# Zero fill moved from a feed-forward to an attention and cut to a quarter, result rows stored from a buffer of their own

## The chip, the core and the metric

One core of a Trainium2 chip. The metric is the device time of one launch in microseconds, the median of several runs. TensorE multiplies, VectorE (DVE) and ScalarE (ACT) work on tiles, GpSimd (POOL) issues indirect DMAs, SyncE (SP) issues most of the plain ones. A DMA is put into a queue by the engine that issues it and raises a semaphore by 16 when it has landed.

## The reference

Two transformer blocks on one sequence of 256 tokens and 1024 features, in float32, each of two layers: attention mixers, feed-forwards, a gated convolution. The last step of the second block is a mixture of experts, and only there the changed memory is used:

```python
logits = (xt @ w_router).astype(jnp.float32) + b_router.astype(jnp.float32)
top_logit, top_e = lax.top_k(logits, TOP_K)          # 2 of 8 experts for each token
top_w = jax.nn.softmax(top_logit, axis=-1)
...
h = jax.nn.silu(xb @ w_gate[e]) * (xb @ w_up[e])     # for the tokens of expert e
return (h @ w_down[e]) * w[:, None].astype(h.dtype)  # and summed over a token's two experts
```

## The kernel before, in words

The kernel is a chain of stages (`build`). Each stage is a block with one instruction stream per engine; the engines meet at its end. Weights come through a ring of three chunks in SBUF (1 MB, or 1.4 MB for down projections). SP loads chunk c + 3 when the engines have done with chunk c (`refill`). In the stages with split weights ScalarE rounds half a chunk to a high part (L888, L1910), VectorE subtracts it to get the low part (L891, L1956), and TensorE makes three products for each pair of tiles (L898 to L900, L1812 to L1814).

Order of the stages around the change: first projections and `product_stage`; the first attention (`attention_stage` from `even_mixer`, in which SP and GpSimd have no work); the out projection `out_stage`; the first feed-forward `wide_ffn_stage` (512 tokens); later stages; `route_stage`; `expert_stage`; `combine_stage`.

In `wide_ffn_stage` the hidden features go in two halves of 11 tiles j. For each j ScalarE, in this order, does the SiLU of tile j - 2, splits the gate weights, makes the middle tap of tile j - 1, splits the up weights. At j == 2 it then calls `clear_slots`, which issues two DMAs from a constant tile of zeros: over all of `in_rows` (10 x 256 rows of 4 KB in device memory) and of `out_rows` (9 x 256 rows), in pieces of 1 KB.

`route_stage` finds each token's two experts and its rank among an expert's tokens. The slot number is (e + 1) * 256 + rank. VectorE makes the numbers in a chain of small steps, each waiting for the one before (`vstep.step`). GpSimd scatters the 256 token rows twice, to `in_rows` (L2084), after the zero fill has landed. Behind this VectorE keeps the largest count of an expert's tokens in `most` (L2134), copies transposed weights from TensorE (L2136) and, after eight products of TensorE (L2072), broadcast weights (L2139).

`expert_stage` has two bodies. If no expert has more than 128 tokens, each engine runs the `own_` one, which is the case here; otherwise the `dense_` one, where every expert takes all tokens. In the `own_` body SP loads, for each expert e, 15 weight chunks, and after the fourth it calls `exchange`: it loads the rows of a later expert from `in_rows` and stores the result of the last one:

```python
sp.wait_ge(*m.out_copied.at(2 * e + 2))
sp.dma_start(slot_rows(m.out_rows.ap(), e), s.out).then_inc(m.out_rows_stored.sem, 16)
```

`s.out` is `m.h[:, :, TOK:TOK + P]`: eight pieces of 128 features (512 bytes) with gaps in each partition. ScalarE fills it from PSUM (`take_out`, L1875) in the next expert, after the earlier store has landed. After the last expert SP stores once more (L1650) and waits for the landing (L1651). `combine_stage` then gathers each token's two result rows by the same slot numbers (L1982), weighs them and adds them to the output.

Of the kernel before, what the change touches and what calls it, by code (L numbers as in the profile page):

```python
# [14 lines left out]
P = 128  # L15
# [94 lines left out]
class Machine:  # L110


    def __init__(self, nc, stack, dram):
        self.nc, self.dram = nc, dram

        def sb(name, shape):
            return stack.enter_context(nc.sbuf_tensor(name, shape, F32))
# [10 lines left out]
        self.mod = sb("mod", [P, 96, 2])  # L128
        self.small = sb("small", [P, 96])
        self.slots = stack.enter_context(nc.sbuf_tensor("slots", [P, 4], mybir.dt.int32))  # L130
        self.choice = sb("choice", [P, 4])
        self.silu = sb("silu_c_rows", [P, KT, 32])
        self.most = stack.enter_context(nc.sbuf_tensor("most", [P, 1], mybir.dt.int32))
# [88 lines left out]
        self.rpb_rows = nc.dram_tensor("rpb_rows", (64, 56, P), F32, kind="Internal")  # L222
        self.dist_rows = nc.dram_tensor("dist_rows", (P, 8, 512), F32, kind="Internal")
        self.in_rows = nc.dram_tensor("in_rows", (NE + 2, TOK, D), F32, kind="Internal")
        self.out_rows = nc.dram_tensor("out_rows", (NE + 1, TOK, D), F32, kind="Internal")
        self.landed = [signal(f"chunk_landed{i}") for i in range(RING)]
        self.ada_landed = [signal(f"ada_landed{i}") for i in range(ADA_SLOTS)]
        self.vstep = Chain(stack.enter_context(nc.semaphore("vector_step")))
# [435 lines left out]
                i += 1  # L664


def attention_stage(m, steps, blocks, scalar_at=None, vector_at=None):


    nc = m.nc  # L670
# [26 lines left out]
    ended = {j + LAG + 2: o for o, j in last.items()}  # L697

    with nc.Block(no_gpsimd_drain=True) as block:

        @block.tensor
        def _(pe):
# [421 lines left out]
def wide_ffn_stage(m, layer, gate, gain, offset):  # L1124
# [19 lines left out]
    with nc.Block(no_gpsimd_drain=True) as block:  # L1144
# [48 lines left out]
        @block.scalar  # L1193
        def _(act):
            def high(u, width):
                if u % 2 == 0:
                    m.wait_chunk(act, u // 2)
                if u >= UNITS:
                    act.wait_ge(*m.unit_done.at(u - UNITS + 1))
                s.width = width  # L1200
                s.high(act, u).then_inc(m.weights_high.sem, 1)

            def middle_tap(j):
                act.wait_ge(*m.unit_done.at(gate_unit(j) + 1))
                if j >= SWIGLUS:
                    act.wait_ge(*m.hidden_ready.at(j - SWIGLUS + 1))
                act.activation(conv(j), gate_bank(j)[:, :], ACT.Identity, bias=shift(j),
                               scale=tap(j, 1)).then_inc(m.conv_mid.sem, 1)

            def silu(j):  # L1210
                act.wait_ge(*m.conv_ready.at(j + 1))
                act.activation(gated(j), conv(j), ACT.Silu).then_inc(m.silu_ready.sem, 1)

            def square(k):
                act.wait_ge(*m.down_added.at(KT + k + 1))
                square_tile(m, act, k, TT)

            norm_root(m, act, TT)
            for half in range(2):
                first = half * ET  # L1220
                for j in range(first, first + ET):
                    if j >= first + 2:
                        silu(j - 2)
                    high(gate_unit(j), D)
                    if j >= first + 1:
                        middle_tap(j - 1)
                    high(gate_unit(j) + 1, D)
                    if j == 0:
                        for k in range(KT):
                            norm_high(m, act, s, k, TT, offset)  # L1230
                    if j == 2:
                        clear_slots(m, act)
                silu(first + ET - 2)
                high(down_unit(half * KT), FE)
                middle_tap(first + ET - 1)
                high(down_unit(half * KT) + 1, FE)
                silu(first + ET - 1)
                if half:
                    load_root_table(m, act)
                    act.wait_ge(*m.hidden_ready.at(FT))  # L1240
                for k in range(2, KT):
                    high(down_unit(half * KT) + k, FE)
                    if half and k >= 3:
                        square(k - 3)
            for k in range(KT - 3, KT):
                square(k)
# [378 lines left out]
def own_loads(m, s, sp):  # L1625

    def slot_rows(rows, e):
        return rows[bass.ds(e, 1), 0:P, :].rearrange("a p d -> p (a d)")

    def exchange(e):  # L1630

        sp.wait_ge(*m.gathered.at(2 * e + 2))
        sp.dma_start(s.rows[:, :], slot_rows(m.in_rows.ap(), e + 2)).then_inc(m.rows_landed.sem, 16)
        sp.wait_ge(*m.out_copied.at(2 * e + 2))
        sp.dma_start(slot_rows(m.out_rows.ap(), e), s.out).then_inc(m.out_rows_stored.sem, 16)

    sp.wait_ge(*m.rows_scattered.at(64))
    sp.dma_start(s.rows[:, :], m.in_rows.ap()[1, 0:P, :]).then_inc(m.rows_landed.sem, 16)
    sp.dma_start(m.out_rows.ap()[0, 0:P, 0:TOK], m.c("zero")).then_inc(m.out_rows_stored.sem, 16)
    with sp.Fori(0, NE - 1) as e:  # L1640
        for k in range(CHUNKS):
            refill_expert(m, sp, e, k)
            if k == 3:
                exchange(e)
    for k in range(CHUNKS - RING):
        refill_expert(m, sp, NE - 1, k)
        if k == 3:
            exchange(NE - 1)
    sp.wait_ge(*m.out_copied.at(2 * NE + 2))
    sp.dma_start(m.out_rows.ap()[NE, 0:P, :], s.out).then_inc(m.out_rows_stored.sem, 16)  # L1650
    sp.wait_ge(*m.out_rows_stored.at(16 * NE + 32))  # L1651


# [66 lines left out]

def dense_scalar(m, s, act):

    for k in range(KT):
        act.activation(s.h_high[:, k, :], m.h[:, k, 0:TOK], ACT.Copy).then_inc(m.acts_high.sem, 1)
    with act.Fori(0, NE) as e:
        for c in range(CHUNKS):
            act.wait_ge(*m.unit_done.at(e * CHUNKS + max(c - 1, 0)))
            g = dense_group(c)
            if g is not None:
                for i in range(group_tiles(g)):  # L1730
                    act.activation(s.silu[:, i, :], s.bank(i, 0), ACT.Silu).then_inc(m.silu_ready.sem, 1)
            m.wait_chunk(act, c, e * (CHUNKS // RING))
            w = chunk_width(c) // 2
            for a in range(2):
                act.activation(s.w_high[:, c % 2, a * w:(a + 1) * w], m.slot(c)[:, a * w:(a + 1) * w], ACT.Copy)\
                   .then_inc(m.weights_high.sem, 1)


def dense_vector(m, s, dve):

    share = m.bias[:, 0:NE * TOK].rearrange("p (e t) -> p e t", e=NE)
    for k in range(KT):
        dve.wait_ge(*m.acts_high.at(k + 1))
        dve.tensor_tensor(s.h_low[:, k, :], m.h[:, k, 0:TOK], s.h_high[:, k, :].bitcast(F32),
                          ALU.subtract).then_inc(m.acts_low.sem, 1)
# [28 lines left out]
class Own:  # L1774


    def __init__(self, m, stack):
        def sb(name, shape, kind=F32R):
            return stack.enter_context(m.nc.sbuf_tensor(f"own_{name}", shape, kind))

        self.m = m
        self.w_high, self.w_low = sb("w_high", [P, BUFFERS, SLOT]), sb("w_low", [P, BUFFERS, SLOT])
        self.x_high, self.x_low = sb("x_high", [P, KT, P]), sb("x_low", [P, KT, P])
        self.y_high, self.y_low = sb("y_high", [P, ET, P]), sb("y_low", [P, ET, P])
        self.rows = sb("rows", [P, D], F32)
        self.silu, self.prod = sb("silu", [P, 2, TOK], F32), sb("prod", [P, 2, TOK], F32)
        self.out = m.h[:, :, TOK:TOK + P]

    def result(self, i):

# [169 lines left out]
                    hidden(e, GROUPS - 1)  # L1960


def clear_slots(m, act):

    for rows in (m.in_rows, m.out_rows):
        flat = rows.ap().rearrange("e r d -> (e r d)").rearrange("(p n w) -> p n w", p=P, w=TOK)
        act.dma_start(flat, m.c("zero").unsqueeze(1).to_broadcast(list(flat.shape))).then_inc(m.slots_cleared.sem, 16)


def combine_stage(m):  # L1970
# [5 lines left out]
    with nc.Block(no_gpsimd_drain=True) as block:  # L1976

        @block.gpsimd
        def _(pool):
            for t in range(2):  # L1980
                for j in range(2):
                    pool.indirect_dma_start(rows[:, t, j, :], None, flat,  # L1982
                                            bass.IndirectOffsetOnAxis(ap=m.slots[:, 2 * j + t:2 * j + t + 1], axis=0))\
                        .then_inc(m.out_rows_landed[t].sem, 16)

        @block.scalar
# [37 lines left out]
def route_stage(m):  # L2024
# [18 lines left out]
    with nc.Block(no_gpsimd_drain=True) as block:  # L2043
# [31 lines left out]

        @block.gpsimd
        def _(pool):
            pool.wait_ge(*m.slots_cleared.at(32))
            pool.wait_ge(*m.tokens_copied.at(4))
            pool.wait_ge(*m.slots_ready.at(1))  # L2080
            flat = m.in_rows.ap().rearrange("e r d -> (e r) d")
# [15 lines left out]
        def _(dve):  # L2097
# [34 lines left out]
            dve.tensor_tensor(weight, tmp, rest, ALU.add).then_inc(m.route_dve.sem, 1)  # L2132
            m.vstep.step(dve, dve.reduce_max(count, m.bank[7][:, 0:8], AX.X))
            m.vstep.step(dve, dve.tensor_copy(m.most[:, :], count))  # L2134
            dve.wait_ge(*m.route_pe.at(2))
            dve.tensor_copy(turned, m.bank[1][0:8, 0:TOK]).then_inc(m.route_dve.sem, 1)  # L2136
            dve.wait_ge(*m.route_pe.at(3))
# [264 lines left out]
def even_mixer(m):  # L2402
# [70 lines left out]
    def scale(dve):  # L2473
        dve.wait_ge(*m.root_ready.at(1))
        m.vstep.step(dve, dve.reciprocal(rstd, root))
        for r in range(4):
# [2 lines left out]
               .then_inc(m.tile_normed.sem, 1)  # L2479

    attention_stage(m, steps, blocks, {16: squares(0), 17: squares(1), 18: squares(2), 19: squares(3), 20: roots},
                    {21: scale})
    m.root_ready.advance(1)
    m.tile_normed.advance(4)

# [856 lines left out]
```

## Time and profile before

| | |
|---|---|
| median of three runs | 2369.45 us (2365.08 to 2372.62) |
| profiled execution | 2373.05 us, span of its instructions 2371.1 us |
| mean granted clock of TensorE | 0.928 |
| busy: TensorE matmul, VectorE, ScalarE, GpSimd | 88%, 53%, 40%, 1% of the span |
| DMA moved | 410.94 MB, mean 173 GB/s |

PE is TensorE's matmuls, PEld its weight loads, an engine with a q (ACTq, SPq) the instruction stream that issues DMAs. Busy shares are means over the span. An idle time is put down to what ended it; "issue" means that nothing visible in the profile was waited for. Tiles carry the program's names: `h_act` is `m.h`, `con` the constants, `x_resid` the residual stream.

### The profile page before, as it was taken

The numbers are of one execution on the slowest core, as the hardware profiler recorded it, in microseconds if no ns is written. First come the engines' busy times: TensorE is split into PE (matmuls) and PEld (weight loads), VectorE is DVE, ScalarE is ACT, GpSimd is POOL, SyncE is SP. The second block draws the span as 40 slices with busy tenths as digits, with TensorE's granted clock in tenths as the row PEclk, the third lists the DMA queues.
The fourth block names the chain that finished last, engine by engine and source line by source line (L and its number), as shares of the span: only waits on it lengthen the run. The fifth ranks groups of instructions, "written<-read, shape, count | busy, mean of one in ns | idle before, by whom it ended". The sixth has DMA issues, their size and how long they took to land. (4 is left out here: it accounts for less than half of the span.)

```text
span 2371.1 us, 30092 instructions
## 1 busy us (share of the span) xinstructions
PE 2092.8 (88%) x11550; PEld 1672.2 (71%) x11550; DVE 1253.8 (53%) x1906; ACT 938.5 (40%) x1478; POOL 31.8 (1%) x50
## 2 busy tenths in 40 slices
PE   6898889879999999857999877999999879999995
PEld 2344357758888866726999764899989757777774
DVE  2235164535445424445775414566556477888874
ACT  2111057323223220303554113744433267777774
POOL 0300000000000000000000000000000000000000
PEclk8999899989999999977999888999999789999998
DMA  9881000295222273202555240045535379999995
GB/s 379 220 269 74 36 36 1 89 323 189 101 89 102 102 282 145 71 18 107 174 194 182 89 164 19 13 166 177 203 135 178 107 276 334 329 339 343 333 346 198
DMA packets 84566, 410.94 MB, mean 173 GB/s; under 512 B 6960, under 2 KB 38832, under 8 KB 42736
## 3 DMA queue, kind: packets, MB, share of 16 engines
q1 hardware_dynamic: 59120, 377.28, 44.1%
q10 hardware_dynamic: 21568, 22.02, 2.7%
q0 software_dynamic: 3776, 10.24, 1.7%
q8 instruction: 69, 1.13, 0.2%
q14 instruction: 33, 0.27, 0.0%
HBM read 377.66 MB, written 31.85 MB: 173 GB/s over the span
## 5 line engine op out<-in xcount | busy, mean ns | idle before, releaser
L1956 DVE TENSOR_TENSOR own_w_low<-ring,own_w_high 128x1024 fp32r<-128x1024 f32 (+1 forms) x240 | 308.0, 1326 | 78.0 <-ACT own_w_high L1910 77.7
L1910 ACT ACTIVATE own_w_high<-ring 128x1024 fp32r<-128x1024 f32 (+1 forms) x240 | 262.1, 1139 | 89.4 <-DMA ring<-in_up 52.6
L2363 PE MATMUL bank<-h_act,ring 128*128 128x256 f32 (+1 forms) x784 | 249.4, 477 | 13.1 <-PEq L2230 5.8
L2363 PEld LDWEIGHTS bank<-h_act,ring 128*128 128x128 f32 x784 | 153.5, 199 | 108.9 <-issue 93.1
L898 PE MATMUL bank<-h_high_ffn,w_high_ffn 128*128 128x256 f32 x704 | 201.4, 286 | 8.2 <-DVE h_low_ffn L437 4.1
L899 PE MATMUL bank<-h_low_ffn,w_high_ffn 128*128 128x256 f32 x704 | 201.1, 286 | 0.0
L900 PE MATMUL bank<-h_high_ffn,w_low_ffn 128*128 128x256 f32 x704 | 201.0, 285 | 0.0
L891 DVE TENSOR_TENSOR w_low_ffn<-ring,w_high_ffn 128x1024 fp32r<-128x1024 f32 (+1 forms) x120 | 159.0, 1327 | 74.0 <-ACT w_high_ffn L888 74.0
L888 ACT ACTIVATE w_high_ffn<-ring 128x1024 fp32r<-128x1024 f32 (+1 forms) x120 | 136.6, 1141 | 139.9 <-PE bank L900 139.9
L597 DVE RECIPROCAL scr<-scr 128x512 f32<-128x512 f32 (+2 forms) x31 | 81.7, 2635 | 170.6 <-ACT scr L575 170.6
L1812 PE MATMUL bank<-own_w_high,own_x_high 128*128 128x512 f32 (+1 forms) x384 | 149.5, 389 | 20.8 <-DVE own_w_low L1956 20.8
L898 PE MATMUL bank<-h_high_wide,w_high_wide 128*128 128x512 f32 x352 | 138.9, 395 | 22.8 <-DVE w_low_wide L891 17.1
L1813 PE MATMUL bank<-own_w_high,own_x_low 128*128 128x512 f32 (+1 forms) x384 | 145.3, 378 | 0.0
L1814 PE MATMUL bank<-own_w_low,own_x_high 128*128 128x512 f32 (+1 forms) x384 | 145.1, 378 | 0.0
L898 PEld LDWEIGHTS bank<-h_high_ffn,w_high_ffn 128*128 128x128 f32 x704 | 137.1, 195 | 8.6 <-DVE w_low_ffn L891 8.6
L899 PE MATMUL bank<-h_low_wide,w_high_wide 128*128 128x512 f32 x352 | 138.5, 393 | 0.0
L900 PE MATMUL bank<-h_high_wide,w_low_wide 128*128 128x512 f32 x352 | 138.2, 392 | 0.0
L899 PEld LDWEIGHTS bank<-h_low_ffn,w_high_ffn 128*128 128x128 f32 x704 | 137.1, 195 | 0.0
L900 PEld LDWEIGHTS bank<-h_high_ffn,w_low_ffn 128*128 128x128 f32 x704 | 137.1, 195 | 0.0
L888 ACT ACTIVATE w_high_wide<-ring 128x1024 fp32r<-128x1024 f32 (+1 forms) x60 | 68.4, 1141 | 123.5 <-PE bank L900 120.6
L899 PE MATMUL bank<-y_low_ffn,w_high_ffn 128*128 128x256 f32 x352 | 99.6, 283 | 0.0
L898 PE MATMUL bank<-y_high_ffn,w_high_ffn 128*128 128x256 f32 x352 | 99.6, 283 | 0.0
(358 smaller groups left out, 4281.0 us busy)
## 6 DMA issues: line engine op xcount, KB each, us to landing
ring<-in_up SPq DMA_DIRECT2D x132, 1024.0 KB, 5.0
ring<-in_down SPq DMA_DIRECT2D x48, 1408.0 KB, 6.9
work<-in_ada SPq DMA_DIRECT2D x26, 1024.0 KB, 14.9
ada_more<-in_ada SPq DMA_DIRECT2D x22, 1024.0 KB, 12.8
ring<-in_in_e SPq DMA_DIRECT2D x12, 1024.0 KB, 12.5
ring<-in_in_c SPq DMA_DIRECT2D x12, 1024.0 KB, 4.8
ring<-in_up0a SPq DMA_DIRECT2D x11, 1024.0 KB, 6.2
ring<-in_up0b SPq DMA_DIRECT2D x11, 1024.0 KB, 5.0
```

The lines of the kernel that those rows point to most:

```text
L597: m.vstep.step(dve, dve.reciprocal(rstd[0:r, b, 0:w], root[0:r, b, 0:w]))
L888: return act.activation(self.w_high[:, u % UNITS, 0:self.width], self.raw(u), ACT.Copy)
L891: return dve.tensor_tensor(self.w_low[:, u % UNITS, 0:self.width], self.raw(u), self.w_high[:, u % UNITS, 0:self.width].bitcast(F32), ALU. ...
L898: pe.matmul(out, self.w_high[:, b, w], high, start=start, stop=False)
L899: pe.matmul(out, self.w_high[:, b, w], low, start=False, stop=False)
L900: return pe.matmul(out, self.w_low[:, b, w], high, start=False, stop=stop)
L1812: pe.matmul(out, high, w_high, start=start, stop=False)
L1813: pe.matmul(out, low, w_high, start=False, stop=False)
L1814: return pe.matmul(out, high, w_low, start=False, stop=stop)
L1910: act.activation(s.w_high[:, c % BUFFERS, a * w:(a + 1) * w], m.slot(c)[:, a * w:(a + 1) * w], ACT.Copy)\
L1956: dve.tensor_tensor(s.w_low[:, c % BUFFERS, a * w:(a + 1) * w], m.slot(c)[:, a * w:(a + 1) * w], s.w_high[:, c % BUFFERS, a * w:(a + 1) * ...
L2363: last = pe.matmul(bank[:, 0:tokens], w[:, j * P:(j + 1) * P], m.h[:, j, 0:tokens], start=(j == 0), stop=(j == KT - 1))
```

## The change

`clear_slots` is called by SP at the start of the first attention and no longer by ScalarE in the feed-forward. It clears, for nine of the ten groups of `in_rows`, the first 128 rows, and the first group of `out_rows`: ten DMAs of 512 KB. `out_rows` has 128 rows a group instead of 256, so the gather needs its own numbers: eight more VectorE steps make `fetched`, (e + 1) * 128 + rank, or 0 where an expert has more than 128 tokens. The result rows get a contiguous buffer `own_out`. The dense body now waits for the scatter. The first store of zeros in `own_loads` (L1639) stays.

```diff
         self.slots = stack.enter_context(nc.sbuf_tensor("slots", [P, 4], mybir.dt.int32))
+        self.fetched = stack.enter_context(nc.sbuf_tensor("fetched", [P, 4], mybir.dt.int32))
...
-        self.out_rows = nc.dram_tensor("out_rows", (NE + 1, TOK, D), F32, kind="Internal")
+        self.out_rows = nc.dram_tensor("out_rows", (NE + 1, P, D), F32, kind="Internal")
...
-def attention_stage(m, steps, blocks, scalar_at=None, vector_at=None):
+def attention_stage(m, steps, blocks, scalar_at=None, vector_at=None, aside=None):
...
+        @block.sync
+        def _(sp):
+            if aside:
+                aside(m, sp)
...
-                    if j == 2:
-                        clear_slots(m, act)
...
-        sp.dma_start(slot_rows(m.out_rows.ap(), e), s.out).then_inc(m.out_rows_stored.sem, 16)
+        sp.dma_start(slot_rows(m.out_rows, e), s.out.rearrange("p k c -> p (k c)")).then_inc(m.out_rows_stored.sem, 16)
...
-    sp.dma_start(m.out_rows.ap()[NE, 0:P, :], s.out).then_inc(m.out_rows_stored.sem, 16)
+    sp.dma_start(m.out_rows.ap()[NE, 0:P, :], s.out.rearrange("p k c -> p (k c)")).then_inc(m.out_rows_stored.sem, 16)
...
-        self.out = m.h[:, :, TOK:TOK + P]
+        self.out = sb("out", [P, KT, P], F32)
...
-def clear_slots(m, act):
-
-    for rows in (m.in_rows, m.out_rows):
-        flat = rows.ap().rearrange("e r d -> (e r d)").rearrange("(p n w) -> p n w", p=P, w=TOK)
-        act.dma_start(flat, m.c("zero").unsqueeze(1).to_broadcast(list(flat.shape))).then_inc(m.slots_cleared.sem, 16)
+def clear_slots(m, sp):
+
+    zeros = m.c("zero").unsqueeze(1).to_broadcast([P, D // TOK, TOK])
+    for rows in [m.in_rows.ap()[e, 0:P, :] for e in range(1, NE + 2)] + [m.out_rows.ap()[0, 0:P, :]]:
+        sp.dma_start(rows.rearrange("p (c w) -> p c w", w=TOK), zeros).then_inc(m.slots_cleared.sem, 16)
...
-                                            bass.IndirectOffsetOnAxis(ap=m.slots[:, 2 * j + t:2 * j + t + 1], axis=0))\
+                                            bass.IndirectOffsetOnAxis(ap=m.fetched[:, 2 * j + t:2 * j + t + 1], axis=0))\
...
-            pool.wait_ge(*m.slots_cleared.at(32))
+            pool.wait_ge(*m.slots_cleared.at(16 * (NE + 2)))
...
             m.vstep.step(dve, dve.tensor_copy(m.most[:, :], count))
+            m.vstep.step(dve, dve.tensor_scalar(count, count, float(P) + 0.5, None, ALU.is_lt))
+            m.vstep.step(dve, dve.scalar_tensor_tensor(out=slot, in0=prio, scalar=float(P), in1=slot,
+                                                       op0=ALU.mult, op1=ALU.add))
+            for j in range(2):
+                m.vstep.step(dve, dve.tensor_tensor(tmp, hit[j], slot, ALU.mult))
+                m.vstep.step(dve, dve.reduce_max(number[:, j, :], tmp, AX.X))
+            m.vstep.step(dve, dve.tensor_scalar(number, number, -float((NE + 1) * P), count, ALU.add, ALU.mult))
+            m.vstep.step(dve, dve.tensor_copy(m.fetched[:, :].rearrange("p (j t) -> p j t", j=2), number))
             dve.wait_ge(*m.route_pe.at(2))
...
     attention_stage(m, steps, blocks, {16: squares(0), 17: squares(1), 18: squares(2), 19: squares(3), 20: roots},
-                    {21: scale})
+                    {21: scale}, aside=clear_slots)
```

## Rows read from the trace of the kernel before

**Rows 1.** Waits, 470 to 535 us: who waited for whom, us in total, times, longest

```profile
ACT h_act L1212 <- issue: 27.9, 1, 27.9
PE bank L898 <- DVE w_low_wide L891: 17.1, 1, 17.1
```

**Rows 2.** Timeline of ScalarE there: start us, length us, what [idle before, releaser]

```profile
482.38 28.82 ACTq L1967 DMA_DIRECT2D out_rows<-con  x1
511.25 0.63 ACT L1212 ACTIVATE h_act<-h_act 128x512 f32<-128x512 f32 x1 [27.86 <-issue]
```

**Rows 3.** Timeline of TensorE's matmuls, same columns

```profile
497.56 0.39 PE L900 MATMUL bank<-h_high_wide,w_low_wide 128*128 128x512 f32 x1
...
515.06 0.77 PE L898 MATMUL bank<-h_high_wide,w_high_wide 128*128 128x512 f32 x1 [17.12 <-DVE w_low_wide L891]
...
519.10 0.39 PE L899 MATMUL bank<-h_low_wide,w_high_wide 128*128 128x512 f32 x1
```

**Rows 4.** Windows: length, busy us (count) of five engines, granted clock, DMA share, GB/s

```profile
498.00:515.00 17.00, 0.00 (x0) 0.00 (x0) 3.02 (x5) 3.19 (x4) 0.00 (x0) 0.61 1.06 372
551.00:700.00 149.00, 149.00 (x659) 123.36 (x659) 66.33 (x82) 38.43 (x40) 0.00 (x0) 1.00 0.28 99
```

**Rows 5.** DMA issues: tiles, engine, count, KB each, median us to landing

```profile
in_rows<-con ACTq DMA_DIRECT2D x1, 10240.0 KB, 34.2
...
out_rows<-con ACTq DMA_DIRECT2D x1, 9216.0 KB, 68.7
...
dist_rows<-vals POOLq DMA_DIRECT2D x1, 2048.0 KB, 47.7
```

**Rows 6.** Timeline of SP's issues, 308 to 450 us (merged)

```profile
311.28 103.37 SPq L273 DMA_DIRECT2D ring<-in_out_e  x3
```

**Rows 7.** A window of the attention

```profile
318.00:390.00 72.00, 68.34 (x505) 52.82 (x504) 52.66 (x170) 60.97 (x189) 0.00 (x0) 1.00 0.01 2
```

**Rows 8.** Timeline of the routing: VectorE, and GpSimd's last scatter

```profile
1885.83 0.17 DVE L2123 TENSOR_TENSOR scr<-scr 128x16 f32<-128x16 f32 x1
1886.04 0.17 DVE L2124 TENSOR_REDUCE scr<-scr 128x2 f32<-128x16 f32 x1
...
1888.73 0.41 DVE L2136 COPY scr<-bank 8x256 f32<-8x256 f32 x1 [0.93 <-PE bank L2066]
1896.43 2.87 DVE L2139 COPY bias<-bank 128x512 f32<-128x512 f32 x4 [7.28 <-PE bank L2072]
...
1891.29 0.96 POOL L2084 DMA_INDIRECT in_rows<-scr,slots  x1 [0.30 <-issue]
```

**Rows 9.** Timeline of the expert stage: SP, ScalarE, TensorE's first and last such pause

```profile
1974.93 0.33 SPq L1633 DMA_DIRECT2D own_rows<-in_rows  x1
1975.55 0.58 SPq L1635 DMA_DIRECT2D out_rows<-h_act  x1
...
1985.38 2.01 ACT L1910 ACTIVATE own_w_high<-ring 128x1024 fp32r<-128x1024 f32 x2 [4.12 <-DMA ring<-in_up]
...
1935.24 0.79 PE L1812 MATMUL bank<-own_w_high,own_x_high 128*128 128x512 f32 x1 [2.67 <-DVE own_w_low L1956]
...
2314.26 0.80 PE L1812 MATMUL bank<-own_w_high,own_x_high 128*128 128x512 f32 x1 [2.35 <-DVE own_w_low L1956]
```

**Rows 10.** Windows of half a microsecond around a store, and in the last store

```profile
1978.50:1979.00 0.50, 0.50 (x5) 0.46 (x4) 0.50 (x1) 0.50 (x3) 0.00 (x0) 1.00 0.89 262
...
1981.00:1981.50 0.50, 0.50 (x4) 0.41 (x3) 0.50 (x1) 0.26 (x1) 0.00 (x0) 1.00 1.16 351
1984.00:1984.50 0.50, 0.50 (x5) 0.41 (x4) 0.00 (x0) 0.00 (x0) 0.00 (x0) 1.00 1.02 426
...
2349.00:2349.50 0.50, 0.00 (x0) 0.00 (x0) 0.00 (x0) 0.00 (x0) 0.00 (x0) 1.00 0.97 294
```

**Rows 11.** Timeline of SP: the last store

```profile
2347.07 0.56 SPq L1650 DMA_DIRECT2D out_rows<-h_act  x1
```

**Rows 12.** Waits of SP's queue, whole kernel

```profile
SPq L1540 <- DMA out_rows<-h_act: 2.9, 1, 2.9
```

More of the change, by code:

```diff
@@ L1627, in slot_rows @@
     def slot_rows(rows, e):
-        return rows[bass.ds(e, 1), 0:P, :].rearrange("a p d -> p (a d)")
+        return rows.ap()[bass.ds(e, 1), 0:P, :].rearrange("a p d -> p (a d)")
     def exchange(e):
         sp.wait_ge(*m.gathered.at(2 * e + 2))
-        sp.dma_start(s.rows[:, :], slot_rows(m.in_rows.ap(), e + 2)).then_inc(m.rows_landed.sem, 16)
+        sp.dma_start(s.rows[:, :], slot_rows(m.in_rows, e + 2)).then_inc(m.rows_landed.sem, 16)
         sp.wait_ge(*m.out_copied.at(2 * e + 2))
-        sp.dma_start(slot_rows(m.out_rows.ap(), e), s.out).then_inc(m.out_rows_stored.sem, 16)
+        sp.dma_start(slot_rows(m.out_rows, e), s.out.rearrange("p k c -> p (k c)")).then_inc(m.out_rows_stored.sem, 16)
     sp.wait_ge(*m.rows_scattered.at(64))
@@ L1721, in dense_scalar @@
 def dense_scalar(m, s, act):
+    act.wait_ge(*m.rows_scattered.at(64))
     for k in range(KT):
@@ L1741, in dense_vector @@
     share = m.bias[:, 0:NE * TOK].rearrange("p (e t) -> p e t", e=NE)
+    dve.wait_ge(*m.rows_scattered.at(64))
     for k in range(KT):
```

## The prediction

> **What bounds the kernel now.** I read the waits first, then the timelines of the places that they name, then the DMA views. Over the whole kernel TensorE is the busiest engine, so the question at each edited place is whether TensorE stands still there, and on whom it waits.
>
> In the waits of the first feed-forward two rows stand out [rows 1]: ScalarE loses 27.9 us to "issue", that is, to nothing that another engine did, and TensorE loses 17.1 us waiting for VectorE's split of a weight tile. ScalarE's timeline names the cause [rows 2]: the second zero fill, issued at 482.38, held ScalarE's sequencer for 28.82 us, and only at 511.25 came the SiLU that stood behind it. TensorE's timeline shows the price [rows 3]: the last matmul before the gap starts at 497.56, the next at 515.06. The windows show that the gap is complete (no matmul in 498 to 515) and that from 551 on TensorE is busy all the time, 149.0 of 149.0 us [rows 4].
>
> In the expert stage TensorE and the DMA engines both run nearly full. There the views to read are ScalarE's wait for a weight chunk right after each store of result rows, TensorE's pause behind it, and the rate at which bytes move around the store [rows 8 to 10].
>
> **Part 1: the fill leaves ScalarE.** Both issues go (10240 and 9216 KB [rows 5]). At full clock TensorE starts a matmul every 149.00 / 659 = 0.226 us [rows 4]. Without the hold the matmul after 497.56 could start at 497.79 instead of 515.06: 17.27 us. After the gap the engine restarts at the low clock (granted 0.61 over the gap [rows 4], that is, on the way to 1.2 of 2.4 GHz): from 515.06 to 519.10 it starts ten matmuls, 4.04 us for what takes 2.26 at full clock, so 1.78 us more. Together **19.05 us**, all on the path that sets the end, as every later stage starts behind TensorE here. What is late next is TensorE itself: the windows from 551 on have the same loop with no idle time. The weight loads of this stage competed with the fill until 551, but TensorE did not wait for them after 519, so quieter DMA engines add nothing. Bounds: 17.3 (the restart cost stays somewhere else) to 19.1.
>
> The Trainium skill speaks against such a gain: DMA: Bandwidth & Descriptors, section "Issuing engines are not separate DMA queues", says that issuing from another engine saves only the sequencer's issue time, usually small beside the transfer. By "usually small", say the 0.66 us that the first fill's issue took in this trace, part 1 would be nearly nothing and the kernel would stay within 5 us of its time. The row of 28.82 us [rows 2] says that here the issue time itself is long, and I go by the row.
>
> **Part 2: the fill comes to SP, in the attention.** Ten issues of 512 KB, 5.24 MB. SP's last loads before it are issued from 311.28, and of the three loads in that row the third is put out when SP has waited until 414.65 [rows 6]; between 318 and 390 the DMA engines move 2 GB/s [rows 7]. In 498 to 515, where almost only the fill moved, the rate was 372 GB/s [rows 4]: 5.24 MB take 14 us. At the rate of both old fills together, 19.92 MB from 481.67 to the landing of the second at 482.38 + 68.7 [rows 2, 5], 287 GB/s, they take 18 us. Should SP be held as ScalarE was, 29 us, it would be free by 347, still 67 us before its next load. Cover: the idle SP queue and DMA engines of the attention; cost **0**. GpSimd's scatter waits for ten fills instead of two, 1500 us later: 0.
>
> **Part 3: eight steps more on VectorE in the routing.** They are chained one by one. Such steps start 0.21 us apart (1885.83, 1886.04 [rows 8]); three of the eight work on one to four columns, a little shorter by my estimate (0.18 to 0.20), so 1.63 us in all. Before, VectorE was idle for 0.93 us until TensorE's transposed weights came at 1888.73 [rows 8]; that hides 0.9. The rest, **+0.75 us**, delays the copy at 1888.73, TensorE's eight products behind it, the copies at 1896.43 and the end of the stage. GpSimd's scatter, last issued at 1891.29 and 0.96 long [rows 8], is done earlier and hides nothing of it. Bounds: 0.5 to 1.7.
>
> **Part 4: stores from a contiguous buffer.** Each store moves 512 KB, before in pieces of 512 bytes, after in rows of 4 KB. The last store stood alone on the DMA engines: 294 GB/s in its middle half microsecond [rows 10]; 1 KB pieces ran at 372 [rows 4]; weight chunks in 8 KB rows at 426 [rows 10]. 524 KB (512 x 1024 bytes) take 1.78 us at 294, 1.41 at 372 and 1.23 at 426. No row shows a 4 KB store to memory. I take 400, nearer to the 8 KB rows: 1.31 us, so **0.5 us less per store** (0.47). Upper bound: inside the loop, six half microseconds around a store (262 to 351 GB/s, mean 300 [rows 10]) lose 3.0 x (1 - 300/426) = 0.9 us against the chunk rate. Lower bound 0.
>
> Does it reach the path? In each expert the chunk load behind the store is late: ScalarE waits 4.12 us for it [rows 9], then TensorE stops, 2.67 us in the first expert and 2.35 in the last, 2.05 as the mean of eight [rows 9]. A chunk that lands 0.5 us earlier shortens each of these pauses by as much, since they are far longer than 0.5. The DMA queue is full from the store to the expert's end, so it all moves up. 8 x 0.5 = **4.0 us**.
>
> The last store is waited for: SP stands 2.9 us until it lands [rows 12]. Its issue took 0.56 us [rows 11]; a load of the same size in 4 KB rows is issued in 0.33 [rows 9]. So 0.23 + 0.5 = **0.7 us**. ScalarE's copies into the buffer keep their shape; the gather at the end fetches the same rows by other numbers: 0.
>
> **Sum.** -19.05 + 0 + 0.75 - 4.0 - 0.7 = -23.0 us. The profiled execution took 2373.05 us (span 2371.1 and some 2 around it), 3.6 above the median of the runs, 2369.45, and at the top of their spread (2365.08 to 2372.62). I take the same saving off the median: **2346.5 us**.
>
> **Rivals.**
> *A: the stores gain nothing.* A 512-byte piece may already move as fast as the queue allows beside the weight loads, the slower half microseconds being the price of writing at all. For it: the loop's slow half microseconds contain 512 KB of reading rows back too. Against: alone on the engines 512-byte pieces ran at 294, 1 KB pieces at 372. Then parts 1 and 3 and the shorter issue of the last store remain: -19.05 + 0.75 - 0.23 = -18.5, 2351 us. The Trainium skill has this as a rule: DMA: Bandwidth & Descriptors, section "Specifications", puts line rate at transfers from 512 B up. By that rule 2351; the trace does not agree as far as a lone store shows it.
> *B: the stores gain more.* 0.9 us each, 7.2; and the pauses that end in a slow first matmul (0.79 and 0.80 us [rows 9]; three of the eight pauses restart at the low clock) shrink enough to keep the clock, 3 x 1.78 = 5.3, and the last store gains 1.1. -19.05 + 0.75 - 7.2 - 5.3 - 1.1 = -32, 2337.5 us. Against: pauses of 1.6 to 2.0 us would still be there in part.
> *C: slower.* The fills stand ahead of out-projection chunk loads on SP's queue. If they moved slowly, SP's load at 414 would land behind them, the out projection would wait, and every load after it. The slowest large write in the trace, 2048 KB in 47.7 us [rows 5], is 44 GB/s: 5.24 MB would end near 318 + 119 = 437, 23 us after the load at 414 was due, which eats the gain. At half of that rate they would end near 556, 142 us late: 2369.45 - 23 + 142 = 2488 us. So it decides below 44 GB/s. Against: the same fill ran at 287 and 372 GB/s on the same constants.
> *D: the change does not do what it says*: TensorE still stops in the first feed-forward. It would need the gap to come from the transfer and not from the hold; but the fill's transfer leaves the stage as well. Then parts 3 and 4 alone, 2365.5 us.
>
> **How the numbers follow.** Forecast 0.62; A 0.20; B 0.12; C 0.03; D 0.03. The forecast's own range is 2342 to 2350. A lies at its upper side and is taken in, with some 2 us for the spread of a median; of B the half nearer to the forecast. So 2338 to 2353. About 0.3% (7 us) is what a measurement of this kernel can tell from no change: faster 0.94 (forecast, A, B), same 0.03 (D and C's mild end), slower 0.03 (C).
>
> **What would show it.** Right: no DMA issue on ScalarE's timeline in the feed-forward and no matmul gap above 1 us in its third pair of tiles; the DMA row of slice 6 (about 318 to 335) busy; VectorE's idle 0.93 us in the routing gone and TensorE's selection products 0.7 us later; ScalarE's wait for the chunk behind each store near 3.6 instead of 4.1, TensorE's pause near 1.5; the last store at some 400 GB/s. Wrong: those half microseconds still near 300 GB/s with 4 KB rows (A), a new wait of SP or ScalarE for chunks at 414 and later (C), or a gap of TensorE near 498 (D).

## The result, and the profile after

The changed kernel takes 2353.4 us (median of five runs, 2348.19 to 2355.38) beside 2372.62 us for the kernel before (five runs on the same chip, 2365.08 to 2373.71): ratio 0.992, 95% interval 0.990 to 0.994. It is faster, by some 19 us where 23 were forecast, and 0.4 us above the upper end of the range. Part of the distance is the base: the forecast was taken off 2369.45, and the kernel before measured 2371.4 to 2373.2 in the result and every later comparison. That is some 3 of the 6.9 us between 2346.5 and 2353.4; the rest is part 4, as the experiments show. The profiled execution took 2354.53 us against 2373.05, 18.5 less, which is rival A's sum.

SP's timeline of the changed kernel (columns as in [rows 2]) holds the fill and the landmarks by which the stages are measured:

```profile
311.45 14.37 SPq L1973 DMA_DIRECT2D in_rows<-con  x9
325.85 1.44 SPq L1973 DMA_DIRECT2D out_rows<-con  x1
412.82 0.34 SPq L274 DMA_DIRECT2D ring<-in_out_e  x1
415.87 61.76 SPq L274 DMA_DIRECT2D ring<-in_up0a  x5
728.23 0.33 SPq L274 DMA_DIRECT2D ring<-in_down0b  x1
1879.47 0.33 SPq L1642 DMA_DIRECT2D own_rows<-in_rows  x1
2329.06 0.35 SPq L1654 DMA_DIRECT2D out_rows<-own_out  x1
2347.80 0.97 SPq L2025 DMA_DIRECT2D y_out<-x_resid  x2
```

The same landmarks of the kernel before, where they have no row yet:

```profile
417.37 62.01 SPq L273 DMA_DIRECT2D ring<-in_up0a  x5
749.02 11.21 SPq L273 DMA_DIRECT2D ring<-in_down0b  x2
1901.43 0.33 SPq L1638 DMA_DIRECT2D own_rows<-in_rows  x1
2366.17 2.16 SPq L2019 DMA_DIRECT2D y_out<-x_resid  x4
```

| landmark | before | after | earlier by | gained since the last |
|---|---|---|---|---|
| first load for the first feed-forward | 417.37 | 415.87 | 1.5 | 1.5 |
| a load for its down projections | 749.02 | 728.23 | 20.8 | **19.3** |
| copy of ranks in the routing (VectorE) | 1885.00 | 1862.05 | 22.9 | 2.2 |
| first load of rows, expert stage | 1901.43 | 1879.47 | 22.0 | **-1.0** |
| last store of result rows | 2347.07 | 2329.06 | 18.0 | **-4.0** |
| store of the output | 2366.17 | 2347.80 | 18.4 | 0.4 |

The 1.5 and the 2.2 us lie in stages whose work did not change; the experiments vary by as much and more there. The bold lines are parts 1, 3 and 4. The second line is the steadiest: the stretch between the first two landmarks took 331.65 us before, 331.04 in the other run with the large fills on ScalarE, and 312.3 to 312.6 in all eleven kernels with the fill on SP. TensorE no longer stops in the feed-forward, and ScalarE's SiLU waits for a neighbour and not for an issue. Two windows (columns as in [rows 4]), the fill's and the old gap's, and ScalarE's row after:

```profile
318.00:333.00 15.00, 14.32 (x98) 10.05 (x96) 13.92 (x31) 11.28 (x30) 0.00 (x0) 1.00 0.99 350
498.00:515.00 17.00, 17.00 (x77) 14.08 (x76) 8.48 (x12) 5.23 (x7) 0.00 (x0) 1.00 0.21 72
```

```profile
482.30 0.63 ACT L1218 ACTIVATE h_act<-h_act 128x512 f32<-128x512 f32 x1 [0.65 <-DVE h_act L1265]
```

In the routing the eight steps stand from 1864.88 to the copy at 1866.76, and the idle time ahead of that copy [rows 8] is gone; VectorE's timeline after:

```profile
1864.69 0.15 DVE L2140 CAST most<-scr 128x1 int32<-128x1 f32 x1
1864.88 0.15 DVE L2141 TENSOR_SCALAR scr<-scr 128x1 f32<-128x1 f32 x1
...
1866.10 0.23 DVE L2147 TENSOR_SCALAR scr<-scr 128x4 f32<-128x4 f32 x1
1866.36 0.36 DVE L2148 CAST fetched<-scr 128x4 int32<-128x4 f32 x1
1866.76 0.41 DVE L2150 COPY scr<-bank 8x256 f32<-8x256 f32 x1
1874.45 2.87 DVE L2153 COPY bias<-bank 128x512 f32<-128x512 f32 x4 [7.28 <-PE bank L2078]
```

The expert stage is where the forecast gain is missing. The waits of TensorE from 1915 to 2325 us (who waited for whom: us in total, times, longest), first before, then after:

```profile
PE bank L1812 <- DVE own_w_low L1956: 16.4, 8, 2.7
PE bank L1822 <- DVE own_y_low L1933: 14.9, 7, 2.8
```

```profile
PE bank L1818 <- DVE own_w_low L1962: 16.4, 9, 2.4
PE bank L1828 <- DVE own_y_low L1939: 21.1, 8, 2.9
```

The first line of each is the wait for late weights, 16.4 us before and 16.4 after (20.8 and 22.2 over the whole stage, landmark to landmark). The second is the wait in front of the down projections. It makes the stage of this profile longer, 15.7 against 21.1 us over the whole stage; but it was 14.3 with the old form of store and 14.5 to 18.0 with the new one in the experiments below (to the whole fill on SP), so it does not follow the form. The windows behind a store in the middle of the loop (compare [rows 10]), and two of the last store, of the changed kernel:

```profile
1957.50:1958.00 0.50, 0.50 (x4) 0.41 (x3) 0.50 (x2) 0.36 (x2) 0.00 (x0) 1.00 1.08 246
1958.00:1958.50 0.50, 0.50 (x3) 0.39 (x3) 0.50 (x1) 0.00 (x0) 0.00 (x0) 1.00 0.82 180
1958.50:1959.00 0.50, 0.50 (x4) 0.39 (x3) 0.50 (x2) 0.00 (x0) 0.00 (x0) 1.00 0.88 205
1959.00:1959.50 0.50, 0.50 (x4) 0.41 (x3) 0.50 (x2) 0.44 (x1) 0.00 (x0) 1.00 0.98 369
...
2330.00:2330.50 0.50, 0.00 (x0) 0.00 (x0) 0.00 (x0) 0.00 (x0) 0.00 (x0) 1.00 1.02 377
2330.50:2331.00 0.50, 0.00 (x0) 0.00 (x0) 0.00 (x0) 0.00 (x0) 0.00 (x0) 1.00 0.95 385
```

Alone, the store is faster, 377 to 385 GB/s where it was 294. Among the weight loads the dip has another shape and the same area: half microseconds of 180 to 246 GB/s for 1.5 us, where 512-byte rows made 262 to 351 for 3 us. Averaged over seven stores and cut into half microseconds, the eight around the dip (2 to 6 us behind the issue of the store) lose, against 425 GB/s, 450 KB before and 440 KB after, 1.06 and 1.04 us of transfer (1.03 with 512-byte and 1.04 with 4 KB rows in the first two experiments).

### The profile page after: what moved, and what is told of

Same layout as the page of the kernel before. It is cut to its first block and busy times, and to the rows that moved or that the text cites. A ratio compares the mean times of both kernels' runs of the same rounds, so it can differ in the third digit from the quotient of the medians.

```text
span 2352.7 us, 30108 instructions
## 1 busy us (share of the span) xinstructions
PE 2090.7 (89%) x11550; PEld 1671.9 (71%) x11550; DVE 1256.2 (53%) x1914; ACT 939.9 (40%) x1478; POOL 31.9 (1%) x50
## 5 line engine op out<-in xcount | busy, mean ns | idle before, releaser
L1818 PE MATMUL bank<-own_w_high,own_x_high 128*128 128x512 f32 (+1 forms) x384 | 148.1, 386 | 22.2 <-DVE own_w_low L1962 22.2
L894 ACT ACTIVATE w_high_wide<-ring 128x1024 fp32r<-128x1024 f32 (+1 forms) x60 | 68.7, 1146 | 128.7 <-PE bank L906 125.8
L1818 PEld LDWEIGHTS bank<-own_w_high,own_x_high 128*128 128x128 f32 x384 | 72.9, 190 | 38.4 <-DVE own_w_low L1962 26.6
```

The lines of the kernel that those rows point to most:

```text
L894: return act.activation(self.w_high[:, u % UNITS, 0:self.width], self.raw(u), ACT.Copy)
L1818: pe.matmul(out, high, w_high, start=start, stop=False)
```

## The experiments

Times are medians beside the kernel before on the same chip; the changed kernel is 2353.4. "Expert stage" is the stretch between the fourth and fifth landmark: 445.64 us before, 449.59 after.

**Is it the form of the store?** The changed kernel with the old form of store.

```diff
-        self.out = sb("out", [P, KT, P], F32)
+        self.out = m.h[:, :, TOK:TOK + P]
...
-        sp.dma_start(slot_rows(m.out_rows, e), s.out.rearrange("p k c -> p (k c)")).then_inc(m.out_rows_stored.sem, 16)
+        sp.dma_start(slot_rows(m.out_rows, e), s.out).then_inc(m.out_rows_stored.sem, 16)
```

> The changed kernel with the result rows back in the second half of h_act, stored in pieces of 512 bytes. Theory S (a store costs the loop the same in either form; the expert stage of the changed kernel's profile, 449.6 us from the first load of rows to the last store, against 445.6 before, is run-to-run spread): the same as the changed kernel within 3 us, near 2353 us, and the last store about 0.2 us longer in its issue. Rival P (my prediction's part 4: rows of 4 KB save 0.5 us a store): 4 to 5 us slower than the changed kernel, near 2358. Rival N (the new buffer makes the stage slower, by 4 us): 4 us faster, near 2349.

2353.24 us (2351.67 to 2357.94), ratio 0.992 [0.991, 0.994]; expert stage 451.28. The time is the changed kernel's: the form gains nothing that can be measured here, where two such medians can be told apart from some 4 us on.

The mirror of it: the kernel before with the new buffer and store, and nothing else of the change.

```diff
-        self.out = m.h[:, :, TOK:TOK + P]
+        self.out = sb("out", [P, KT, P], F32)
...
```

> The kernel before with the contiguous buffer alone. Theory S: no change, ratio to before 0.998 to 1.001. Rival P: 4.7 us faster, ratio 0.998. Rival N: 4 us slower, ratio 1.002. The profile tells more than the time: under S TensorE's pause behind each store stays near 2.05 us in the mean, under P it falls to 1.5.

2370.45 us, ratio 0.9995 [0.9986, 1.0004]; expert stage 448.44. No change, the same answer from the other side, and the closer one: the interval allows a gain of 3.3 us at most, and part 4 wanted 4.7. TensorE's wait for late weights over the whole stage was 20.8 and 22.3 us with 512-byte rows and 20.2 to 22.2 in five profiles with 4 KB rows. So the 4 us that the expert stage is longer after belong to neither form: with 512-byte rows it was 445.6 and 451.3 us, with 4 KB rows 446.3 to 450.1 in five profiles.

**The steps in the routing.** The eight steps moved behind the copy of the transposed weights.

```diff
-            m.vstep.step(dve, dve.tensor_scalar(count, count, float(P) + 0.5, None, ALU.is_lt))
...
             dve.tensor_copy(turned, m.bank[1][0:8, 0:TOK]).then_inc(m.route_dve.sem, 1)
+            m.vstep.step(dve, dve.tensor_scalar(count, count, float(P) + 0.5, None, ALU.is_lt))
...
```

> The changed kernel with the eight steps for the gather's numbers moved behind the copy that TensorE's selection products wait for, into VectorE's idle 7.28 us. Theory: the changed kernel pays 0.95 us for them in the routing (the eight take 1.88 us, 0.93 of it idle before); here nothing, so 1 us faster, which the profile shows as an idle time of about 0.9 before the copy and a first load of rows about 1 us earlier against the start of the routing. Rival: another engine ends that stage, and nothing moves.

VectorE's timeline of this run:

```profile
1864.28 0.41 DVE L2142 COPY scr<-bank 8x256 f32<-8x256 f32 x1 [0.92 <-PE bank L2072]
...
1866.09 0.42 DVE L2150 CAST fetched<-scr 128x4 int32<-128x4 f32 x1
1872.04 2.87 DVE L2153 COPY bias<-bank 128x512 f32<-128x512 f32 x4 [5.53 <-PE bank L2078]
```

The idle 0.92 us is back, and the steps stand in the wait for TensorE's products. From the copy of ranks to the first load of rows it takes 16.49 us, 17.42 in the changed kernel, 16.43 before: 0.93 us. The whole time, 2351.13 (2348.88 to 2353.41), cannot tell so little.

**Hold or transfer?** The quartered fill issued by ScalarE at the old place in the feed-forward.

```diff
+                    if j == 2:
+                        clear_slots(m, act)
...
-                    {21: scale}, aside=clear_slots)
+                    {21: scale})
```

> The changed kernel with the quartered fill issued by ScalarE at its old place in the feed-forward instead of by SP in the attention. Theory Q (an issuing engine is held for as long as its queue needs to take in the fill; SP was held 15.8 us for these ten, TensorE bore 11.5 of the 28.8 us of before, that is 28.8 - 17.3): ScalarE is held some 16 us, TensorE pauses some 4 to 5 us, 5 us slower than the changed kernel. Rival H (only a fill of the old size fills the queue): ten issues of 0.4 to 0.7 us, 4 to 7 us in all, under the 11.5 us that TensorE bears: no pause, as fast as the changed kernel, so that quartering alone would have done. Rival L: the place alone decides, and the pause is as long as before, 17 us.

2359.33 us (2355.85 to 2364.48), ratio 0.995 [0.993, 0.996], 6 us slower than the changed kernel. ScalarE's timeline and TensorE's next matmul after its wait:

```profile
480.48 0.69 ACTq L1975 DMA_DIRECT2D in_rows<-con  x1
481.21 12.19 ACTq L1975 DMA_DIRECT2D in_rows<-con  x8
493.43 1.62 ACTq L1975 DMA_DIRECT2D out_rows<-con  x1
495.10 0.63 ACT L1218 ACTIVATE h_act<-h_act 128x512 f32<-128x512 f32 x1 [12.89 <-issue]
...
498.92 0.47 PE L904 MATMUL bank<-h_high_wide,w_high_wide 128*128 128x512 f32 x1 [2.16 <-DVE w_low_wide L897]
...
500.48 0.63 PE L906 MATMUL bank<-h_high_wide,w_low_wide 128*128 128x512 f32 x1
```

ScalarE is held 14.6 us and TensorE stops for 2.16; held 28.82 us [rows 2] it stopped for 17.1 [rows 1]. In both, some 12 us of hold pass before TensorE runs out of work, and its next matmul starts 3.8 us behind the first SiLU after the hold (495.10 to 498.92, before 511.25 to 515.06 [rows 2, 3]), while in the kernel before the fill still moved. So it is the hold of the issuing engine, less the work in stock, that was paid. About 4 of the 6 us stand in the feed-forward (its loads run from 416.37 to 732.84, 4.1 us longer than after): 2.3 us between matmuls, and some 1.6 because from 499.69 to 503.33 TensorE started nine matmuls 0.40 us apart instead of 0.226 (granted clock 0.53 there, near the low level). The other 2 us stand in later stages whose work is the same. Theory Q holds in kind; its pause of 4 to 5 us was too long, its 5 us in all about right.

**Place or quarter?** The whole fill of the kernel before, issued by SP in the attention.

```diff
-    for rows in [m.in_rows.ap()[e, 0:P, :] for e in range(1, NE + 2)] + [m.out_rows.ap()[0, 0:P, :]]:
-        sp.dma_start(rows.rearrange("p (c w) -> p c w", w=TOK), zeros).then_inc(m.slots_cleared.sem, 16)
+    for rows in (m.in_rows, m.out_rows):
...
```

> The changed kernel, with the fill not quartered: SP issues the whole 19.9 MB in the first attention, in the two large DMAs of the kernel before. Theory I (only the place counts: SP and the DMA engines have nothing else there until SP's next load at 412.8): at the 350 GB/s of the changed kernel's fill the transfer takes 57 us, from 311 to 368; SP is held for at most that and loads on time; 2353 us, as the changed kernel. Rival M (the quarter counts too: four times the bytes under the attention slow its work, or the fill runs into the loads for the feed-forward): SP's next load starts later than 413, the first feed-forward starts later, and the time is 3 us or more above 2353.

2355.67 us (2353.47 to 2358.27), ratio 0.992 [0.990, 0.994]. SP's timeline, and the window at the start of the fill:

```profile
311.74 30.56 SPq L1973 DMA_DIRECT2D out_rows<-con  x1
412.39 0.34 SPq L274 DMA_DIRECT2D ring<-in_out_e  x1
```

```profile
318.00:333.00 15.00, 14.65 (x100) 10.36 (x102) 13.92 (x32) 10.89 (x29) 0.00 (x0) 1.00 1.08 386
```

The hold of 30.56 us, longer than the one that cost 19 us, costs nothing here: the next load is on time, and the feed-forward's stretch takes 312.34 us, 312.36 in the changed kernel. By the intervals theory I; the median is 2.3 us higher, too little to tell a price of the quarter from the spread. The move is what gained; the quartering did not have to be there for it.

**What does a store in the loop cost at all?** Each of the loop's stores cut to 64 KB. This kernel leaves out seven of eight pieces of the loop's result rows, so its output is incomplete, and SP clears all nine groups of `out_rows` in the attention (its next load starts at 411.79, on time).

```diff
-        sp.dma_start(slot_rows(m.out_rows, e), s.out.rearrange("p k c -> p (k c)")).then_inc(m.out_rows_stored.sem, 16)
+        sp.dma_start(slot_rows(m.out_rows, e)[:, 0:P], s.out[:, 0, :]).then_inc(m.out_rows_stored.sem, 16)
...
```

> The changed kernel with each of the eight stores inside the expert loop cut from 512 KB to 64 KB (only one of eight row tiles is stored, so the output is incomplete), and the fill extended over all nine groups of result rows. It tells what a store inside the loop costs at all. Theory V (the store's bytes are what the loop pays for): 448 KB less at 336 GB/s is 1.33 us a store, 10.7 us in eight; ScalarE's wait for the chunk behind the store falls from 3.2 us to below 2, TensorE's pause of 2.0 us falls to about 1, the expert stage gets some 10 us shorter and the time is near 2343. Rival R (the loop goes by the pace at which the ring of weight chunks is emptied, and what a store takes is made up from idle time of the DMA engines, 8 to 9% of the loop): the stage stays within 3 us of the changed kernel's 445 to 451 and the time within 3 us of 2353. If R holds, no form of store could have gained there.

2340.75 us (2337.46 to 2342.31), ratio 0.986 [0.984, 0.988]: 12.6 us less, 1.6 a store; expert stage 438.04, 11.6 less. Waits of TensorE as above, and windows behind a store:

```profile
PE bank L1818 <- DVE own_w_low L1962: 3.9, 7, 1.1
```

```profile
1957.50:1958.00 0.50, 0.50 (x4) 0.41 (x3) 0.50 (x2) 0.50 (x1) 0.00 (x0) 1.00 1.25 481
1958.00:1958.50 0.50, 0.50 (x3) 0.40 (x3) 0.50 (x2) 0.50 (x2) 0.00 (x0) 1.00 0.98 408
1958.50:1959.00 0.50, 0.50 (x4) 0.41 (x3) 0.50 (x2) 0.50 (x1) 0.00 (x0) 1.00 1.08 459
```

The dip is gone, and the wait for late weights falls from 16.4 to 3.9, by 12.5 us, which is the whole gain. Theory V holds for stores. The prediction was right that a store's bytes reach the path here; a 4 KB row just does not make them fewer or, among loads, faster.

The same cut on the loads of input rows; seven eighths of the rows that the experts work on are then stale:

```diff
-        sp.dma_start(s.rows[:, :], slot_rows(m.in_rows, e + 2)).then_inc(m.rows_landed.sem, 16)
+        sp.dma_start(s.rows[:, 0:P], slot_rows(m.in_rows, e + 2)[:, 0:P]).then_inc(m.rows_landed.sem, 16)
```

> The changed kernel with each of the eight loads of input rows inside the expert loop cut from 512 KB to 64 KB (the experts then work on rows of which seven eighths are stale). Theory V: the load's bytes cost the loop as much as the store's, about 1.3 us each, some 10 us: near 2343. Rival R: made up from idle time, 2350 to 2356. Under theory W (it is the order of the two, load and store back to back, that makes the chunk behind them late) this run and the one with short stores gain about the same, each about half of the pause: 1 us an expert, 8 us.

2350.7 us (2350.46 to 2355.96), ratio 0.990 [0.989, 0.992]. TensorE's wait, and windows in the dip, still there:

```profile
PE bank L1818 <- DVE own_w_low L1962: 13.6, 15, 1.4
```

```profile
1962.00:1962.50 0.50, 0.50 (x4) 0.36 (x3) 0.50 (x1) 0.50 (x1) 0.00 (x0) 1.00 0.74 180
1963.00:1963.50 0.50, 0.50 (x4) 0.41 (x3) 0.50 (x2) 0.46 (x2) 0.00 (x0) 1.00 0.67 203
```

2.7 us less, 0.3 a load, by the time and by the wait (16.4 to 13.6). That is not clear of zero: the expert stage, 446.30, is as long as the shortest with whole loads. Neither theory V (10 us) nor W (8 us) holds for the load, and the time lies in R's range: equal bytes, at most about a fifth of the store's price. The dip belongs to the store.

**Where does a store cost?** Load and store earlier and apart:

```diff
-            if k == 3:
-                exchange(e)
+            if k == 0:
+                fetch(e)
+            if k == 2:
+                store(e)
...
```

> The changed kernel with the load of the next rows put behind the first weight chunk of an expert and the store behind the third, where both stood behind the fourth. Nothing is left out. Theory W (load and store back to back make one chunk 1 MB late, and TensorE pauses 2.0 us for it): apart, each delays one chunk by 512 KB; the pause falls to about 1 us or vanishes, and the time falls by up to 8 us, to 2345 to 2349. Rival V (the loop pays for bytes, wherever they stand): the same 2353. Rival L (SP now waits earlier for the rows gathered or the result copied, so weight chunks queue behind it): each period gets longer by that wait, 1 us or more, and the time rises above 2358.

2358.24 us (2356.58 to 2363.87), ratio 0.994 [0.992, 0.996], 5 us slower than the changed kernel. W falls: apart, they leave the wait for late weights as it was over the whole stage, 21.0 us in 21 pauses where it was 22.2 in 11. The time is L's, but not its mechanism: SP's only waits in the loop are those for ring slots, as before. What made it slower stays open.

In the changed kernel the loop has two stretches, by windows of one expert, 8 us ahead of the exchange to 32 behind it, and the 14 us after that:

```profile
1946.40:1986.40 40.00, 35.17 (x170) 28.61 (x169) 31.98 (x35) 29.32 (x38) 0.00 (x0) 1.00 0.98 371
1986.40:2000.40 14.00, 12.88 (x67) 10.80 (x66) 11.54 (x11) 10.70 (x11) 0.00 (x0) 1.00 0.78 253
```

In the first the DMA engines have next to no time left (share 0.98, 0.95 to 0.98 for the other experts); in the second they have (0.78, 0.73 to 0.82 for the others but the last). Three runs place the store by that, the first behind the thirteenth chunk (for the last expert the twelfth):

```diff
             if k == 3:
-                exchange(e)
+                fetch(e)
+            if k == 12:
+                store(e)
...
```

> The changed kernel with each store of the loop put behind the thirteenth weight chunk that SP issues for an expert, where it stood behind the fourth (behind the twelfth for the last expert); the load of rows stays. Nothing is left out. In the changed kernel the DMA engines are busy 0.9 to 1.0 from 8 us before the exchange to 32 us behind it, and 0.4 to 0.8 (119 to 295 GB/s) from 32 to 46 us behind it. Theory T (a store costs the loop time only where the chunks are late already): in the second stretch, some 31 us behind the old place, it costs nothing; the eight stores gain what the run with short stores gained, 12.6 us, the dip to 200 to 220 GB/s is gone from the old place, and the time is 2339 to 2344. Rival X (a write slows the loads wherever it stands): the dip moves with the store, the chunks behind it come late there; 2350 to 2356. Rival Y (the store now lands after ScalarE wants the buffer again, 39.9 us behind the exchange): ScalarE waits up to 3 us an expert for it, and the time is 2353 to 2375.

2346.0 us (2344.56 to 2346.86), ratio 0.989 [0.987, 0.991]; expert stage 439.74. The waits of TensorE and of ScalarE (1915 to 2325 us), and a window behind the store's new place:

```profile
PE bank L1825 <- DVE own_w_low L1969: 6.2, 13, 1.0
...
ACT own_out L1888 <- DMA out_rows<-own_out: 5.8, 4, 2.3
```

```profile
1986.50:1987.00 0.50, 0.50 (x4) 0.45 (x4) 0.05 (x1) 0.41 (x1) 0.00 (x0) 1.00 0.55 150
```

7.4 us are gained, three fifths of what short stores gained; the dip moved along (150 GB/s), and the wait for late weights fell by 10.2 us. The expert stage alone tells less of a difference, 9.9 us shorter against 11.6 with short stores. Theory T holds in kind and missed in size. Some of rival Y is there: ScalarE waits 5.8 us for landings. Whether these are what is missing was not tried.

The same with `k == 8`, some 16 us behind the old place and inside the full stretch:

> The same with the store behind the ninth weight chunk, some 17 us behind its old place, still in the stretch in which the DMA engines are busy 0.9 to 1.0. It tells the stretch from the pair: theory T: the price stays, 2350 to 2356, and the dip and TensorE's late chunk stand 17 us later. Rival W (it is the load of rows and the store back to back that cost; one by itself is caught up): 2341 to 2348.

```profile
PE bank L1835 <- DVE own_y_low L1946: 26.7, 8, 3.7
PE bank L1825 <- DVE own_w_low L1969: 3.0, 3, 1.5
```

2353.26 us (2349.47 to 2355.87), ratio 0.992 [0.990, 0.994], the changed kernel's time. The first wait for late weights is nearly gone (3.0), but that in front of the down products grew from 21.1 to 26.7, and TensorE runs slower after these longer pauses: over the stage its granted clock is 0.94 (0.97 in the changed kernel), and the same 1892 matmuls keep it busy for 408.7 us instead of 402.4. The time is T's, though the late work stands in another wait; the pair apart is no gain.

The store behind the thirteenth chunk, with 512-byte rows from the activations:

> The store behind the thirteenth chunk as in the first run of these, but without the contiguous buffer: rows of 512 bytes from the activations, as in the kernel before. Theory T: where the DMA engines have idle time the form does not matter either: within 2 us of the first run, 2339 to 2344. Rival F (the lone store at the end moved 294 GB/s with 512-byte rows and 380 with 4 KB rows, so in the emptier stretch the form does count, and the store of 512-byte rows lands 0.5 us or more later, after ScalarE wants its buffer): 1 us an expert more, 2347 to 2352.

```profile
PE bank L1825 <- DVE own_w_low L1969: 4.6, 12, 1.2
...
ACT h_act L1888 <- DMA out_rows<-h_act: 4.5, 4, 1.6
```

2345.21 us (2341.87 to 2346.68), ratio 0.988 [0.986, 0.990], expert stage 439.45: the same as with the buffer. The form did not count there either; F falls.

Both at once, the store behind the thirteenth chunk and the eight steps behind the copy:

> The store behind the thirteenth chunk, and the eight steps of VectorE behind the copy of ranks as in the run of that name. Theory T with the 0.93 us of the steps: 2338 to 2343, some 30 us under the kernel before and some 13 under the changed one. Under rival X: 2350 to 2355.

2346.69 us (2337.46 to 2353.69), ratio 0.989 [0.987, 0.990]. It has the gain of the store's place; its runs spread over 16 us, so 0.93 us more can't be seen. The simplest version that beats both kernels is the changed one with the store at `k == 12`.

## Why the prediction missed, step by step

- *Part 1, right.* -19.05 forecast; 19.3 by the landmarks, the gap gone and the clock full in its window (0.61 before [rows 4], 1.00 after). The whole fill on SP, and the quarter on ScalarE, tell that the issuing engine's hold was the price. The Trainium skill (DMA: Bandwidth & Descriptors, "Issuing engines are not separate DMA queues") says that issuing from several engines saves only the time of the issue, usually small beside the transfer. Here the trace does not agree: the issue held its engine for 28.82 of the 68.7 us to landing [rows 2, 5], and for 30.56 and 14.6 us in the experiments.
- *Part 2, right.* SP was held 15.8 us (14 to 18 were forecast for the transfer, 29 at most for the hold), the fill ran at 350 GB/s, the load at 412.82 came on time. Even 30.56 us of hold were covered.
- *Part 3, right in kind.* +0.98 us against +0.75, inside its bounds: the last two steps took 0.26 and 0.40 us to what followed, and I had estimated 0.18 to 0.20.
- *Part 4, the step that failed.* The term "0.5 us less per store" was forecast to give -4.0 in the loop and, with the shorter issue, -0.7 at the end. The runs with the one form and the other show no gain in the loop (3.3 us at most by the closest interval, for loop and end together), and at the end only the issue got shorter, by 0.2. Two things went wrong in it. The rate was read from a store alone and carried into a full queue: alone, 4 KB rows are indeed faster (377 to 385 GB/s, near the 400 that I took), but among loads the loss was 1.06 and 1.04 us. And at the end the issue shrank from 0.56 to 0.35, while SP's wait for the landing did not (2.9 us [rows 12], now 3.0; 2.9 with either form in the first two experiments), so the faster transfer did not come out as time:

```profile
SPq L1544 <- DMA out_rows<-own_out: 3.0, 1, 3.0
```

- *Reaching the path, right.* Fewer bytes at that place shorten TensorE's wait one for one (12.5 of 12.6 us).
- *The rivals.* A is the case that came, for the reason it named: the slow half microseconds are the price of writing at all. I gave it 0.20 on the strength of the lone store. The Trainium skill (DMA: Bandwidth & Descriptors, "Specifications") puts line rate at transfers from 512 B up, and by that rule 2351 was to come. The loop agrees in that the form made no difference (1.06 and 1.04 us lost a store); the lone store, 294 against 377 to 385 GB/s, does not. B, C and D fell. With A at its due weight, and the base at 2372, the range would have reached past 2354.

## What to carry to other kernels

A DMA's price is that of its place: ask whether what stands beside it there has any slack, and move it before reshaping it. The same fill cost 19 us on an engine with 12 us of work in stock and nothing on an idle queue; the same store cost 1.6 us where weight chunks were late already and, by the two medians, some 0.7 us when placed 30 us later (0.2 by the expert stage). And a rate measured on a transfer alone says little of what it costs in a full queue: measure its cost there by leaving most of its bytes out.

## What was not expected of the hardware

- A store among loads slows all transfers: 512 KB in 4 KB rows brought the total down to 180 to 246 GB/s for 1.5 us, below the store's own 377 to 385 alone, and the same bytes in 512-byte rows to 262 to 351 for 3 us. Why the areas are equal no run here shows.
- Cutting a store in the loop from 512 to 64 KB gained 1.6 us, cutting a load next to it as much gained 0.3, not clear of zero.
- SP or ScalarE was held 14.6 to 15.8 us by ten fills of 512 KB, and 28.8 to 30.6 us by a fill of 9.4 MB issued right behind one of 10.5 MB.
- After a pause of 17.1 us TensorE's first matmul took 0.77 us [rows 3]. After one of 2.16 us the first took 0.47, the next two 0.40 and 0.39, and only then came nine at the low level's pace, 0.40 us apart, until 503.33: this pause cost some 1.6 us more than the gap itself.
